# Layer norms by token halves, with the second column chunk normed ahead of the weight split

## The edit

At the two boundaries the norm goes by token halves instead of by column chunks. `norm_and_feed` replaces `norm_root`, `norm_chunk` and DVE's `feed_weights` there: row tile 0 gets its residual, statistics, root and its first 512 columns; then row tile 1 gets residual and statistics; then `x_lo` of row tile 0 is made; then row tile 1 gets root and first 512 columns; then columns 512 to 1023 of each row tile in turn, and only then the weight splits go on. `norm_ready`, for which POOL waits, is now raised by the reciprocal of row tile 1. PE multiplies the first two groups row tile by row tile (`two_groups`), both at the start of the product behind the norm and at the end of the last block ahead of it (`rows_last`), so that row tile 0 is complete 6 matmuls earlier. Batches 2 and 3 are transposed and made hi and lo in a row after the first two groups. The fillers go from (19, 15) to (3, 6, 3, 4, 5). The small split of the forget weights moves behind the norm. POOL's program is not touched. The norm with index 0 keeps its order.

```diff
-LN_FILL = (19, 15)
+LN_FILL = (3, 6, 3, 4, 5)
...
+            def two_groups(kt, first, last, hi, lo, ready=None):
+                slot = c.value("g") % SLOTS
+                for r in range(R):
+                    for i in range(2):
+                        if ready:
+                            ready(r, i)
+                        if r == 0:
+                            pe.wait_ge(sem("lo_done"), c.next("lo_done"))
+                        half_group((slot + i) % SLOTS, r, kt + i * GK, first and i == 0, last and i == 1, hi, lo)
+                c.next("g", 2)
...
+            def feed_normed(m, hook=None):
+                chunk_of = normed(m)
+                fed = c.value("tp_free")
+                pe.wait_ge(sem("tp_free"), fed)
+                def rows_ready(r, i):
+                    if i == 0:
+                        keep_warm(LN_FILL[2 * r])
+                        pe.wait_ge(sem("chunk"), 3 * m + r + 1)
+                        for t in range(2):
+                            for kk in range(2):
+                                ins = T(ps[:, TP + t, kk * S + r * P:kk * S + (r + 1) * P],
+                                        x_res[:, r, (2 * t + kk) * P:(2 * t + kk + 1) * P], ident[:, :])
+                            ins.then_inc(sem("tp_done"), 1)
+                        c.next("tp_free", 2)
+                        keep_warm(LN_FILL[2 * r + 1])
+                    pe.wait_ge(sem("tp_free"), fed + 2 * r + i + 1)
+                two_groups(0, True, False, x_hi, x_lo, ready=rows_ready)
+                for t in (2, 3):
+                    chunk_of(t)
+                    feed_batch(x_res, t)
+                keep_warm(LN_FILL[4])
+                for j in range(2, KT // GK):
+                    pe.wait_ge(sem("tp_free"), fed + 4 + j - 1)
+                    group(j * GK, False, j == KT // GK - 1, x_hi, x_lo)
+                    if j + 2 < KT // GK:
+                        chunk_of(j + 2)
+                        feed_batch(x_res, j + 2)
+                    if hook:
+                        hook(j)
...
+            def rows_normed(r, vecs):
+                cols = slice(0, NB)
+                dve.bn_aggr(mv[:, r, :], flat(stats[:, r, :, :])).then_inc(sem("dve_step"), 1)
+                dve.wait_ge(sem("dve_step"), c.next("dve_step"))
+                dve.tensor_scalar(sd[:, r:r + 1], mv[:, r, 1:2], 1.0, LN_EPS, ALU.mult, ALU.add)\
+                    .then_inc(sem("var"), 1)
...
+                centre(cols, (r,))
+                dve.wait_ge(sem("root"), c.next("root"))
+                done = "dve_step" if r == 0 else "norm_ready"
+                dve.reciprocal(rstd[:, r:r + 1], sd[:, r:r + 1]).then_inc(sem(done), 1)
...
+            def norm_and_feed(i, alpha, vecs, scale=None):
+                residual(i, alpha, True, (0,))
+                rows_normed(0, vecs)
+                residual(i, alpha, True, (1,))
+                for t in range(2):
+                    lo_rows(t, 0, scale)
+                rows_normed(1, vecs)
+                second = slice(NB, 2 * NB)
+                centre(second, (0,))
+                rescale(second, (0,))
+                for t in range(2):
+                    lo_rows(t, 1, scale)
+                centre(second, (1,))
+                rescale(second, (1,)).then_inc(sem("chunk"), 1)
+                split()
+                for t in (2, 3):
+                    lo_batch(x_hi[:, 2 * t:2 * t + 2, :], x_lo[:, 2 * t:2 * t + 2, :], t, scale)
+                split()
...
```

More of the change, by code:

```diff
@@ L565, in group, with half_group, weights @@
                 for r in range(R):
[L566 to L576, removed]
-                c.next("g")
-            def weights(kts=KT, hi=x_hi, lo=x_lo, n=NB, hook=None, before=None):
+                    half_group(slot, r, kt, first, last, hi, lo, n)
+                c.next("g")
+            def half_group(slot, r, kt, first, last, hi, lo, n=NB):
+                if first and some(c.value(f"tile_out{r}")):
+                    pe.wait_ge(sem(f"tile_out{r}"), c.value(f"tile_out{r}"))
+                for t in range(GK):
+                    rows = slice(r * P, (r + 1) * P)
+                    for k, (x, w) in enumerate(((hi, w_hi), (hi, w_lo), (lo, w_hi))):
+                        ins = mm(ps[:, ACC + r, 0:n], x[:, kt + t, rows], w[:, slot, t, 0:n],
+                                 start=first and t == 0 and k == 0, stop=last and t == GK - 1 and k == 2)
+                if r == 1:
+                    ins.then_inc(sem("w_used"), 1)
+                elif last:
+                    ins.then_inc(sem("tile0_done"), 1)
+            def two_groups(kt, first, last, hi, lo, ready=None):
[8 more added lines that the diff above has]
+                c.next("g", 2)
+            def weights(kts=KT, hi=x_hi, lo=x_lo, n=NB, hook=None, before=None, rows_last=False):
                 groups = kts // GK
@@ L583, in weights @@
                         before(j)
+                    if rows_last and j == groups - 2:
+                        two_groups(j * GK, j == 0, True, hi, lo)
+                        break
                     if isinstance(c.value("g"), int) and c.value("g") == 0:
@@ L930, in _ @@
                 if f0 == 0:
[L931 removed]
+                    feed_normed(1)
                 else:
@@ L1610, in gated_at, with residual @@
                     c.next(f"tile_out{r}")
-            def residual(i, alpha, stat):
+            def residual(i, alpha, stat, rows=range(R)):
                 cols = ds(i * NB, NB)
-                for r in range(R):
+                for r in rows:
                     tile_done(r)
@@ L1624, in residual, with centre @@
                         dve.wait_ge(sem("dve_step"), c.next("dve_step"))
-            def centre(cols):
-                for r in range(R):
+            def centre(cols, rows=range(R)):
+                for r in rows:
                     x = x_res[:, r, cols]
@@ L1951, in _ @@
                 weights(kts=4)
-                residual(b, ALPHA, True)
-            norm_root(96)
+                if b < 3:
+                    residual(b, ALPHA, True)
             def hidden(feeding=False, hook=None):
                 if feeding:
-                    feed_weights(x_hi, x_lo, norm=norm_chunk)
+                    norm_and_feed(3, ALPHA, 96)
                 else:
```

118 lines of the change are left out of this document (76 added, 42 removed).

## The program it belongs to

```python
def layer_norm(x, g, b):
    xf = x.astype(jnp.float32)
    mu = xf.mean(-1, keepdims=True)
    var = jnp.square(xf - mu).mean(-1, keepdims=True)
    return ((xf - mu) * lax.rsqrt(var + LN_EPS) * g + b).astype(x.dtype)
...
        x = layer_norm(ALPHA * x + y, ln_g[l, 0], ln_b[l, 0])
        y = mem_cross_attention(x, mem, w_q_mem[l], w_kv_mem[l], w_o_mem[l])
        x = layer_norm(ALPHA * x + y, ln_g[l, 1], ln_b[l, 1])
        y = swiglu(x, w_ffn_in[l], w_ffn_out[l])
        x = layer_norm(ALPHA * x + y, ln_g[l, 2], ln_b[l, 2])
```

## Where the time went without the edit

| | us |
|---|---|
| median of 3 runs | 2251.15 (2250.2 to 2252.2) |
| the profiled execution, whole | 2250.64 |
| its span, first to last instruction | 2248.8 |
| PE busy | 2231.8 (99%) |
| DVE busy | 1307.9 (58%) |
| ACT busy | 1038.8 (46%) |
| POOL busy | 173.0 (8%) |
| mean granted TensorE clock | 0.998 |

### One profiled run, no edit

The page is one execution under the profiler, slowest core; times in us unless marked ns, Lnnn a source line. Parts: engine busy times, 40 slices in busy tenths (PEclk is TensorE's granted clock), DMA queues, the critical chain, the costliest instruction groups (busy, mean ns, idle before and its releaser), DMA issues.

```text
span 2248.8 us, 29509 instructions
## 1 busy us (share of the span) xinstructions
PE 2231.8 (99%) x10256; PEld 1849.3 (82%) x10256; DVE 1307.9 (58%) x1571; ACT 1038.8 (46%) x1239; POOL 173.0 (8%) x175
## 2 busy tenths in 40 slices
PE   9999999999999999999999999999999999999999
PEld 8888888888888788888888888877888888888887
DVE  5555655566667854454445545566666656645674
ACT  4444445545444444433444344435445454445643
POOL 1000000001203210000000000003000000200020
PEclk9999999999999999999999999999999999999999
DMA  7755654556755365656655565555566665765554
GB/s 234 227 174 164 185 159 159 189 163 213 263 177 198 123 230 181 197 190 193 192 189 187 187 197 186 192 172 159 161 194 197 195 194 171 218 186 174 168 188 167
DMA packets 216454, 421.29 MB, mean 187 GB/s; under 512 B 15240, under 2 KB 19376, under 8 KB 214448
## 3 DMA queue, kind: packets, MB, share of 16 engines
q1 hardware_dynamic: 212928, 401.79, 56.5%
q0 software_dynamic: 3168, 17.82, 2.4%
q10 hardware_dynamic: 272, 0.52, 0.1%
HBM read 417.97 MB, written 2.11 MB: 187 GB/s over the span
## 4 chain that ended last, share of the span: by engine, by line
PE 96%; DVE 2%; POOL 1%; DMA 0%; ACT 0%; issue 0%; ACTq 0%; SPq 0%; DVEq 0%
PE b_ps L571 90%; PE b_ps L599 1%; PE b_ps L616 1%; PE b_ps L668 1%; DVE b_w_lo L1479 1%; PE b_ps L683 1%; POOL b_x_res L499 1%; DVE b_x_res L1630 0%; DVE b_x_res L1639 0%; PE b_ps L677 0%; PE b_ps L759 0%; PE b_ps L736 0%; POOL b_x_res L510 0%; POOL b_x_res L505 0%; PE b_ps L684 0%; DMA b_gate_a<-in_x 0%
## 5 line engine op out<-in xcount | busy, mean ns | idle before, releaser
L1479 DVE TENSOR_TENSOR b_w_lo<-b_stage,b_w_hi 128x1024 fp32r<-128x1024 f32 (+1 forms) x762 | 935.2, 1246 | 618.1 <-ACT b_w_hi L1065 615.3
L1065 ACT ACTIVATE b_w_hi<-b_stage 128x1024 fp32r<-128x1024 f32 (+1 forms) x762 | 794.5, 1054 | 685.2 <-PE b_ps L571 656.7
L571 PE MATMUL b_ps<-b_w_hi,b_x_hi 128*128 128x512 f32 (+1 forms) x2364 | 938.5, 397 | 0.7 <-DVE b_w_lo L1479 0.5
L571 PE MATMUL b_ps<-b_w_hi,b_x_lo 128*128 128x512 f32 (+1 forms) x2364 | 921.0, 390 | 0.0
L571 PE MATMUL b_ps<-b_w_lo,b_x_hi 128*128 128x512 f32 (+1 forms) x2364 | 919.4, 389 | 0.0
L571 PEld LDWEIGHTS b_ps<-b_w_hi,b_x_lo 128*128 128x128 f32 x2364 | 444.5, 188 | 93.6
L571 PEld LDWEIGHTS b_ps<-b_w_hi,b_x_hi 128*128 128x128 f32 x2364 | 445.0, 188 | 92.2 <-issue 3.2
L571 PEld LDWEIGHTS b_ps<-b_w_lo,b_x_hi 128*128 128x128 f32 x2364 | 445.2, 188 | 87.6
L571 PE MATMUL b_ps<-b_w_hi,b_ff_h 128*128 128x512 f32 x352 | 137.3, 390 | 0.0
L571 PE MATMUL b_ps<-b_w_hi,b_ff_l 128*128 128x512 f32 x352 | 137.0, 389 | 0.0
L571 PE MATMUL b_ps<-b_w_lo,b_ff_h 128*128 128x512 f32 x352 | 136.9, 389 | 0.0
(11 more groups left out here) (294 smaller groups left out, 1462.3 us busy)
## 6 DMA issues: line engine op xcount, KB each, us to landing
b_stage<-in_w_in SPq DMA_DIRECT2D x335, 512.0 KB, 4.2
b_stage<-in_w_ffn_in SPq DMA_DIRECT2D x176, 512.0 KB, 4.5
b_stage<-in_w_ffn_out SPq DMA_DIRECT2D x88, 512.0 KB, 4.1
b_stage<-in_w_out SPq DMA_DIRECT2D x64, 512.0 KB, 4.0
b_stage<-in_w_up SPq DMA_DIRECT2D x24, 512.0 KB, 4.1
b_stage<-in_w_o_dsa SPq DMA_DIRECT2D x16, 512.0 KB, 4.7
b_stage<-in_w_o_moba SPq DMA_DIRECT2D x16, 512.0 KB, 4.3
b_stage<-in_w_kv_mem SPq DMA_DIRECT2D x16, 512.0 KB, 3.5
```

The lines of the kernel that those rows point to most:

```text
L571: ins = mm(ps[:, ACC + r, 0:n], x[:, kt + t, rows], w[:, slot, t, 0:n], start=first and t == 0 and k == 0, stop=last and t == GK - 1 and k ...
L1065: act.activation(w_hi[:, slot, :, 0:n], stage[:, slot, :, 0:n], ACT.Copy)\
L1479: dve.tensor_tensor(w_lo[:, slot, :, 0:n], stage[:, slot, :, 0:n], w_hi[:, slot, :, 0:n].bitcast(F32), ALU.subtract).then_inc(sem("lo_done ...
```

## On the chip

The edit hardly moved the run time (+0.28%).

The changed kernel takes 2257.21 us (median of 11 runs, 2256.39 to 2265.88), the kernel before beside it 2251.17 (11 runs). The ratio is 1.0028, with a 95% interval of 1.0020 to 1.0036: slower by 6 us, beyond what a measurement of this kernel can tell from no change. The profiled execution has a span of 2255.2 us, 6.4 more than before.

The account below looks back on a forecast made before the run. POOL's norm work was taken to bound PE at batch 6 of both boundaries. Terms 1.6 + 0.5 + 3.6 = +5.7 us on 2250.64 gave 2256.3, stated as 2256.5 for the median; range 2250.5 to 2260.5.

Parts of the forecast that it names:

- last step: End of the sum: profiled execution forecast at 2256.3 us, run median 0.5 us above it, stated as 2256.5.
- POOL decides when PE passes batch 6: Both boundaries: PE passes batch 6 only when POOL has done columns 1536 to 2047, however early PE starts.
- POOL's start: POOL starts at 773.04 at the first boundary, 2.3 us later, and 1515.89 at the second, 1.5 us later.
- POOL's total: POOL's work per boundary: 23.7 us at the first, 23.9 at the second, range 22 to 26.
- Batch 6: PE gets batch 6 at 796.8 at the first boundary, +1.6 us, and 1539.8 at the second, +0.5.
- The clock: PE's clock falls to half behind the wait ahead of batch 6: +3.6 us over two boundaries, from 0 to about 6.
- rival 1: POOL decides, but the clock holds or falls at only one boundary: +0.5 to +4 us, 2251.7 to 2255; chance 0.31.
- PE's side: First boundary: transposes from 769.40, first matmul 771.3, group 2 at 780.3; PE's waits for DVE fall from 10 us below 6.
- The shape of the wait: PE stands still about 5 us in one piece for POOL ahead of batch 6 at both boundaries.
- the gain that arrives: POOL takes under 20 us at both boundaries and the clock holds: 2245 us and below; chance 0.05.
- rival 4: POOL held up more at the boundaries, 25.5 to 26 us: +4 us more with the clock loss, 2260; chance 0.12.

## Afterwards

### Why the prediction was right, point by point

The time was predicted at 2256.5 and is 2257.2. The prediction's last step has a slip, 2256.3 + 0.5 is 2256.8 and not 2256.5, which changes nothing.

- **POOL decides when PE passes batch 6.** Right: the chain shows it, and leaving out its two-input steps (a total of 11.4 and 10.4 us instead of 24.6 and 24.3) gave the changed kernel 17.4 us. It was too strong for the kernel before, where DVE stood nearly level with POOL.
- **POOL's start.** Predicted at 773.04 and 1515.89; measured, less the 0.2 and 3.9 us of delay ahead of them, at 772.57 and 1515.55. Walking down DVE's new order with the durations of the earlier trace rows was good to 0.5 us. The step in it that looked like a detail, `norm_ready` raised by row tile 1's reciprocal behind a whole row tile's work, is the one that made the change a loss.
- **POOL's total.** Predicted 23.7 and 23.9 from pieces that no row showed; measured 24.6 and 24.3. The first L499 pair was near (5.19 for 5.35), the second half too short (11.5 and 12.1 for 10.7): DVE's idle time there helped POOL less than assumed. The deviation stayed within 22 to 26.
- **Batch 6.** +1.6 and +0.5 predicted, +2.0 and +0.5 measured. That this is so close is partly luck: POOL started 0.5 and 0.3 us earlier than predicted and worked 0.9 and 0.4 longer, and the two errors nearly cancel.
- **The clock.** +3.6 predicted, 1.6 + 2.1 by the rows, 3.3 by the runs with spare transposes. Without this term the forecast would have been rival 1, and it was the least certain of the three. The later runs show why: after 1.9 us the clock may hold. After 3.3 and 5.4 us it fell.
- **PE's side.** First transposes 769.40 and 769.53, first matmul 771.3 and 771.32, group 2 at 780.3 and 780.73. PE's waits for DVE fell to some 5.5 us, below the 6 given.
- **The shape of the wait.** "About 5 us in one piece ahead of batch 6" held at the second boundary only (5.4, with 0.6 ahead of batch 4). At the first it was 2.25 ahead of batch 4 and 3.3 ahead of batch 6; the text had allowed for it, and rival 1 had counted it as a reason why the clock might hold. It fell all the same. The wait of 2.25 dropped the clock as well, for the group between, but POOL hid that.

Of the rivals, the gain that arrives (2245 and below) was reached only with POOL's steps left out. With all the work done, an earlier POOL gave 3.4 us against the kernel before (2247.67), and a POOL relieved by ACT nothing that can be told from no change. A POOL held up for 25.5 us and more (rival 4) was not met in any variant; the longest total was 25.2.

### What to carry to other kernels

When a change lets one engine run ahead, look for the next thing that it must wait for and ask whether the change moved the *start* of that thing. Here one semaphore, raised one row tile later, turned a shorter path into a longer one, and moving it back was worth 10 us. A part that readies one half early is worth its time only if the next engine starts on that half. And taking work off one of two engines that slow each other need not relieve them: it moves the rest of its work beside something else, and behind it the next bound, here the weight loads, may already stand.

### What the runs showed of the hardware

- POOL's steps do not all disturb DVE alike. Beside the one-input step (subtract and multiply by per-partition numbers, L499) most of DVE's 512-column steps with two SBUF inputs kept their 0.75 us (the longest of the changed kernel took 1.17), while POOL's own instruction grew from 2.07 to 2.6 us and more. Beside the two-input steps both grow: a DVE step of 512 columns from 0.7 to 1.7, a split from 1.2 to 2.3, POOL's from 1.3 to as much as 2.3.
- After a wait of 1.9 us TensorE's granted clock fell to half in one execution and held in another, with the same work from the wait on and nearly the same ahead of it. In eleven executions of one kernel the mean granted clock, 1.000 or 0.998 to 0.999, parts the six fast times from the five that are 1.1 us or more longer.
- The half-speed stretch behind one wait cost 1.6 to 2.1 us: 12 matmuls in 3.87 to 4.43 us instead of 2.75, and four transposes in 1.12 instead of 0.66.
- A weight load of 512 KB that took 4.5 us in the median took 9.61 and 11.38 us when it was issued among others that DVE's norm had held back.
